# The samples' output product in four column groups of the array, with the residual and the final gain in that layout

### Which function is being tuned?

```python
h = rms_norm(x, norm_g)
u, g_pool, v_a, v_b, g_conv = split(h @ w_in)              # (.., 1024) @ (1024, 2560)
pool_out = silu(g_pool) * (pool_mix(pooled(u_ext)) * pool_scale)
c = silu(layer_norm(causal_dwconv(v_ext, dw_w) + dw_b))
conv_out = silu(g_conv) * (c @ pw_w + pw_b)
y = x + concat([pool_out, conv_out]) @ w_out               # (.., 1024) @ (1024, 1024)
y = y * rsqrt(mean(y * y, -1) + 1e-6) * final_g
```

### What does the change do?

The samples' output product is done by 32 matmuls of 256 columns in place of 16 of 512: column quarter j of W_out goes to partitions 32j to 32j+31 of one bank. The residual rows and `final_g` come in that layout from a new packed input (128 x 640 floats, which lies where `XH` was), together with a block matrix of four by four 32 x 32 identities. The squares then give four partial sums for each row; one f32 matmul with the block matrix, behind tile 8's product, adds them and puts the total on all four partitions. The epsilon is added on VectorE, the root taken on GpSimd, the scale done behind tile 9's additions, and the samples' output has the shape 128 x 256, put back in order by the host.

```diff
+    hp_d = din("hpack", (128, 640))
...
-    ys_d = dout("ys", (32, 1024))
+    ys_d = dout("ys", (128, 256))
...
         XH, o = at(o, "XH", (64, 1024), F32)
+        HPK = at(o - 4096, "HPK", (128, 640), F32)[0]
+        XHR, FGH, BLK = HPK[:, 0:256], HPK[:, 256:512], HPK[:, 512:640]
...
+        def pe_out_h():
+
+            b = bank('oh')
+            pe.wait_ge(d_wout, 0)
+            for e_ in range(8):
+                if e_ < 4:
+                    lh = MIXPH[:, e_, :]
+                    pe.wait_ge(mixph, 0)
+                else:
+                    lh = MIXCH[:, e_ - 4, :]
+                    pe.wait_ge(mixch, e_ - 4)
+                for j in range(4):
+                    ins = pe.run(nc.tensor.matmul, PSB_[b][32 * j:32 * j + 32, 0:256], lhsT=lh,
+                                 rhs=WOUT[:, e_, 256 * j:256 * j + 256], start=e_ == 0, stop=e_ == 7)
+            done(ins, 'oh')
+
+        def pe_sum_h():
+            b = bank('hs')
+            pe.wait_ge(osq, 'h')
+            done(pe.run(nc.tensor.matmul, PSB_[b][:, 0:1], lhsT=BLK, rhs=STAT[:, 66:67], start=True, stop=True), 'hs')
...
                 if p == 7:
-                    pe_out('h', 0)
-                    pe_out('h', 1)
+                    pe_out_h()
+                if p == 8:
+                    pe_sum_h()
...
+        def act_osq_h():
+            act.wait_ge(xadd, 'h')
+            act.wait_ge(osq, 7)
+            osq.inc(act.run(nc.scalar.activation, out=JUNKB[:, 0:256], in_=XHR, func=AF.Square, scale=1.0 / 32.0,
+                            accum_out=STAT[:, 66:67]), 'h')
...
                 if p == 7:
-                    act_osq('h')
+                    act_osq_h()
...
+        def dve_add_h():
+            landed(dve, 'oh')
+            dve.wait_ge(d_hp, 0)
+            xadd.inc(dve.run(nc.vector.tensor_tensor, out=XHR, in0=PSB_[where['oh']][:, 0:256], in1=XHR, op=ALU.add), 'h')
+
+        def dve_eps_h():
+            landed(dve, 'hs')
+            heps.inc(dve.run(nc.vector.tensor_scalar, out=STAT[:, 67:68], in0=PSB_[where['hs']][:, 0:1],
+                             scalar1=EPS_RMS, scalar2=None, op0=ALU.add), 0)
+
+        def dve_fin_h():
+            dve.wait_ge(ors, 'h')
+            xfin.inc(dve.run(nc.vector.scalar_tensor_tensor, out=XHR, in0=XHR, scalar=STAT[:, 67:68], in1=FGH,
+                             op0=ALU.mult, op1=ALU.mult), 'h')
...
                 if p == 7:
-                    dve_add('h', 0)
-                    dve_fin(7)
-                    dve_add('h', 1)
-                    before = 'h'
+                    dve_add_h()
+                if p == 8:
+                    dve_eps_h()
+                if p == 9:
+                    dve_fin_h()
...
+        def pool_oroot_h():
+            pool.wait_ge(heps, 0)
+            ors.inc(pool.run(nc.gpsimd.tensor_tensor, out=STAT[:, 67:68], in0=STAT[:, 67:68], in1=NEGH[:, 0:1],
+                             op=ALU.pow), 'h')
...
-                if p == 7:
-                    pool_oroot('h')
+                if p == 8:
+                    pool_oroot_h()
...
             for ch in range(3):
                 sp_wtab(ch)
+            sp.wait_ge(hg, 'h')
+            d_hp.inc(sp.run(nc.sync.dma_start, out=HPK[:], in_=hp_d), 0)
             sp_shuffle(1)
...
-                if p == 7:
-                    sp_y('h')
+                if p == 9:
+                    sp.wait_ge(xfin, 'h')
+                    d_ys.inc(sp.run(nc.sync.dma_start, out=ys_d, in_=XHR), 0)
```

More of the change, by code:

```diff
@@ L262, in emit_program @@
         d_yl = {(p, hf): sig("d_yl%d%d" % (p % 2, hf), 16) for p in (NPH - 2, NPH - 1) for hf in range(2)}
-        d_ys, d_st = sig("d_ys", 16), sig("d_st", 16)
+        d_ys, d_st, d_hp = sig("d_ys", 16), sig("d_st", 16), sig("d_hp", 16)
+        heps = sig("heps")
         const, idb, one, gb, cast_d, cast_p = [
@@ L282, in taken @@
             kind, key = (unit, 0) if isinstance(unit, str) else (unit[0], unit[1:])
-            if kind in ('uh', 'lnh', 'vbh', 'vah', 'gph', 'pmh', 'gch', 'lth'):
+            if kind in ('uh', 'lnh', 'vbh', 'vah', 'gph', 'pmh', 'gch', 'lth', 'oh', 'hs'):
                 return {'uh': (uh, 'halo'), 'lnh': (lnzh, 0), 'vbh': (thh, 0), 'vah': (vh, 0), 'gph': (sgph, 0),
-                        'pmh': (mixph, 0), 'gch': (sgch, 0), 'lth': (lnoth, 0)}[kind]
+                        'pmh': (mixph, 0), 'gch': (sgch, 0), 'lth': (lnoth, 0), 'oh': (xadd, 'h'), 'hs': (heps, 0)}[kind]
             if kind in ('gain', 't'):
@@ L328, in stat @@
             return STAT[:, c:c + 1]
-        def xr_of(p):
-            return XH[0:32, :] if p == 'h' else XR[p % 6][:]
         def wait_win(e, m):
@@ L491, in pe_out @@
         def pe_out(p, nh):
-            n = 32 if p == 'h' else 128
-            b = bank(('o', p, nh))
+            b, q, pq = bank(('o', p, nh)), p // 4, p % 4
             pe.wait_ge(d_wout, 0)
             for e_ in range(8):
[L496 to L501, removed]
-                else:
[L503 to L510, removed]
+                if e_ < 4:
+                    lh = PL[:, e_, p, :]
+                    pe.wait_ge(mixp, (q, e_))
+                else:
+                    lh = MIXC[q % 2][:, e_ - 4, pq * 128:(pq + 1) * 128]
+                    pe.wait_ge(mixc, (q, e_ - 4))
+                ins = pe.run(nc.tensor.matmul, PSB_[b][:], lhsT=lh, rhs=WOUT[:, e_, nh * 512:(nh + 1) * 512],
                              start=e_ == 0, stop=e_ == 7)
             done(ins, ('o', p, nh))
+        def pe_out_h():
+            b = bank('oh')
+            pe.wait_ge(d_wout, 0)
+            for e_ in range(8):
+                if e_ < 4:
+                    lh = MIXPH[:, e_, :]
[11 more added lines that the diff above has]
+            done(pe.run(nc.tensor.matmul, PSB_[b][:, 0:1], lhsT=BLK, rhs=STAT[:, 66:67], start=True, stop=True), 'hs')
         def tensor_program():
@@ L757, in act_osq @@
             if p:
-                act.wait_ge(osq, 7 if p == 'h' else 'h' if p == 8 else p - 1)
-            osq.inc(act.run(nc.scalar.activation, out=JUNKB[0:n, :], in_=xr_of(p), func=AF.Square, scale=1.0 / 32.0,
-                            accum_out=stat(p, 2)[0:n, :]), p)
+                act.wait_ge(osq, 'h' if p == 8 else p - 1)
+            osq.inc(act.run(nc.scalar.activation, out=JUNKB[:], in_=XR[p % 6][:], func=AF.Square, scale=1.0 / 32.0,
+                            accum_out=stat(p, 2)), p)
         def lcol(p):
@@ L1112, in dve_add @@
         def dve_add(p, nh):
-            unit, xr = ('o', p, nh), xr_of(p)
-            n = 32 if p == 'h' else 128
+            unit, xr = ('o', p, nh), XR[p % 6][:, nh * 512:(nh + 1) * 512]
             landed(dve, unit)
[L1116 to L1122, removed]
+            dve.wait_ge(d_xr[p % 6], p)
+            xadd.inc(dve.run(nc.vector.tensor_tensor, out=xr, in0=PSB_[where[unit]][:], in1=xr, op=ALU.add), (p, nh))
         def dve_fin(p):
-            n, xr = 32 if p == 'h' else 128, xr_of(p)
+            xr = XR[p % 6][:]
             dve.wait_ge(ors, p)
@@ L1128, in dve_fin @@
             dve.wait_ge(xadd, (p, 1))
-            xfin.inc(dve.run(nc.vector.scalar_tensor_tensor, out=xr, in0=xr, scalar=stat(p, 3)[0:n, :],
-                             in1=FGB[0:n, :], op0=ALU.mult, op1=ALU.mult), p)
+            xfin.inc(dve.run(nc.vector.scalar_tensor_tensor, out=xr, in0=xr, scalar=stat(p, 3), in1=FGB[:],
+                             op0=ALU.mult, op1=ALU.mult), p)
+        def dve_add_h():
[10 more added lines that the diff above has]
+                             op0=ALU.mult, op1=ALU.mult), 'h')
         def dve_xf(p, hf):
@@ L1281, in pool_oroot @@
         def pool_oroot(p):
-            n = 32 if p == 'h' else 128
-            ss, r = stat(p, 2)[0:n, :], stat(p, 3)[0:n, :]
+            ss, r = stat(p, 2), stat(p, 3)
             pool.wait_ge(osq, p)
@@ L1286, in pool_oroot @@
             pool.wait_ge(oeps, p)
-            ors.inc(pool.run(nc.gpsimd.tensor_tensor, out=r, in0=ss, in1=NEGH[0:n, 0:1], op=ALU.pow), p)
+            ors.inc(pool.run(nc.gpsimd.tensor_tensor, out=r, in0=ss, in1=NEGH[:, 0:1], op=ALU.pow), p)
+        def pool_oroot_h():
+            pool.wait_ge(heps, 0)
+            ors.inc(pool.run(nc.gpsimd.tensor_tensor, out=STAT[:, 67:68], in0=STAT[:, 67:68], in1=NEGH[:, 0:1],
+                             op=ALU.pow), 'h')
         def pool_oroot_halves(p):
@@ L1384, in sp_y @@
             sp.wait_ge(xfin, p)
[L1385 to L1388, removed]
+            d_y[p % 6].inc(sp.run(nc.sync.dma_start, out=yp_d[p], in_=XR[p % 6][:]), p)
         def sync_program():
@@ L1548 @@
     )
+    fgh = np.repeat(np.asarray(inp['final_g'], np.float32).reshape(4, 256), 32, axis=0)
+    blk = np.tile(np.eye(32, dtype=np.float32), (4, 4))
     in_maps = []
@@ L1556 @@
             xh[32:64] = xpr[b, 2048 - 32:2048].reshape(2, 16, 1024).transpose(1, 0, 2).reshape(32, 1024)
+        hp = np.concatenate([xh[0:32].reshape(32, 4, 256).transpose(1, 0, 2).reshape(128, 256), fgh, blk], axis=1)
```

(4 more changed lines are left out.)

### Where does the old version spend its time?

How to read it: one execution, slowest core, us unless ns; L and a number is a source line. 1 busy time by engine, 2 the same in 40 slices (tenths; PEclk the granted TensorE clock), 3 DMA queues, 4 the chain that set the end, 5 groups by cost and what they waited for, 6 DMA issues and landing times.

```text
span 277.9 us, 4607 instructions; the slowest of 8 cores (274.9 to 277.9 us)
## 1 busy us (share of the span) xinstructions
PE 256.3 (92%) x1768; PEld 140.5 (51%) x1768; DVE 177.1 (64%) x288; ACT 153.7 (55%) x271; POOL 57.4 (21%) x106
## 2 busy tenths in 40 slices
PE   4389998879999999999999799999999999999991
PEld 1178457547644454444666454545544544454440
DVE  1551255166399999999976564357573765657883
ACT  1455278767822468753299826825706542354374
POOL 0325633284400010006000002102201210121231
PEclk9999999997999999999999999999999999999997
DMA  5999999500399873539995019031426543445235
GB/s 105 332 302 326 338 303 341 180 0 4 91 135 193 194 126 114 77 114 195 132 144 114 0 38 343 21 132 75 151 78 226 170 143 143 164 157 212 92 151 226
DMA packets 23096, 44.37 MB, mean 160 GB/s; under 512 B 9665, under 2 KB 13377, under 8 KB 22946
## 3 DMA queue, kind: packets, MB, share of 16 engines
q1 hardware_dynamic: 21298, 38.90, 45.1%
q0 software_dynamic: 1488, 4.85, 10.9%
q10 hardware_dynamic: 288, 0.33, 0.3%
HBM read 38.00 MB, written 10.93 MB: 176 GB/s over the span
## 4 chain that ended last, share of the span: by engine, by line
PE 75%; DMA 8%; ACT 5%; DVE 3%; POOL 3%; issue 2%; SPq 2%; ACTq 0%; DVEq 0%
PE PS L50 75%; DMA STG<-w_in 5%; DMA VS<-cconv 3%; POOL STAT L50 3%; SPq L50 2%; DVE XR L50 2%; ACT HT L50 1%; ACT JUNKB L50 1%; ACT LNOT L50 1%; DVE HG L50 1%; ACT HG L50 1%; DVE XH L50 1%; POOL VS L50 0%; ACT WT L50 0%; ACT XF L50 0%
## 5 line engine op out<-in xcount | busy, mean ns | idle before, releaser
L50 PE MATMUL PS<-HT,WIN 128*128 128x512 bf16 (+1 forms) x832 | 148.3, 334 | 3.1 <-ACT HT L50 1.8
L50 PEld LDWEIGHTS PS<-HT,WIN 128*128 128x128 bf16 x832 | 71.8, 100 | 67.4 <-ACT HT L50 2.6
L50 ACT ACTIVATE JUNKB<-XR 128x1024 bf16<-128x1024 f32 (+1 forms) x20 | 17.7, 886 | 46.6 <-DVE XR L50 46.6
L50 POOL TENSOR_SCALAR STAT<-STAT 128x1 f32<-128x1 f32 (+2 forms) x34 | 12.8, 376 | 104.5 <-ACT JUNKB L50 73.3
L50 DVE TENSOR_TENSOR XR<-PS,XR 128x512 f32<-128x512 f32 x32 | 22.0, 688 | 19.2 <-PE PS L50 19.1
L50 ACT ACTIVATE WT<-WTAB,PP 128x384 bf16<-128x384 f32 x64 | 33.8, 604 | 0.0
L50 PE MATMUL PS<-WOUT,PL 128*128 128x512 bf16 x128 | 32.9, 379 | 0.0
L50 PE MATMUL PS<-WOUT,MIXC 128*128 128x512 bf16 x128 | 32.8, 379 | 0.0
L50 DVE SCALAR_TENSOR_TENSOR HG<-XA,STAT,GB 128x1024 bf16<-128x1024 f32 x16 | 20.5, 1284 | 15.2 <-POOL STAT L50 15.0
L50 ACT ACTIVATE HT<-PS 128x1024 bf16<-128x1024 bf16 x16 | 16.4, 1023 | 11.3 <-PE PS L50 11.3
L50 ACT ACTIVATE HG<-XA 128x1024 bf16<-128x1024 f32 x16 | 16.9, 1054 | 10.3 <-DMA XA<-xp 8.6
(11 more groups left out here) (104 smaller groups left out, 266.5 us busy)
## 6 DMA issues: line engine op xcount, KB each, us to landing
XA<-xp SPq DMA_DIRECT2D x16, 512.0 KB, 15.8
XR<-xp SPq DMA_DIRECT2D x16, 512.0 KB, 3.4
STG<-w_in SPq DMA_DIRECT2D x12, 512.0 KB, 17.0
yp<-XR SPq DMA_DIRECT2D x12, 512.0 KB, 2.7
vdram<-VST SPq DMA_DIRECT2D x4, 520.0 KB, 4.1
VS<-vdram SPq DMA_DIRECT2D x4, 520.0 KB, 5.5
WIN<-w_in POOLq DMA_DIRECT2D x2, 1024.0 KB, 20.5
WOUT<-w_out POOLq DMA_DIRECT2D x1, 2048.0 KB, 20.0
```

Source lines behind the costliest of these rows:

```text
L50: ins = fn(*args, **kw)
```

### How long did it take before?

| | before |
|---|---|
| median of 3 runs | 277.8 us (277.72 to 278.41) |
| the profiled execution's own time | 278.99 us |
| span of its slowest core (core 5) | 277.9 us |
| spans of the eight cores | 274.9 to 277.9 us |
| PE busy | 256.3 us (92%) |
| DVE busy | 177.1 us (64%) |
| ACT busy | 153.7 us (55%) |
| POOL busy | 57.4 us (21%) |
| chain that ended last, by engine | PE 75%, DMA 8%, ACT 5%, DVE 3%, POOL 3% |

### What happened to the run time?

Run time went down by 1.0%.

The changed kernel takes 275.37 us (median of 6 runs, 274.89 to 275.89) beside 278.21 us of the kernel before (6 runs, 277.72 to 278.6): ratio 0.990 with a 95% interval of 0.988 to 0.992, that is 2.8 us, and 2.3 to 3.3 us by the interval. The profiled execution took 274.89 us, with a span of 273.8 us on its slowest core (core 6).

A forecast was written before the change was run, and what follows sets the result against it. The prediction took TensorE to bound the output phase and summed 277.8 - 2.4 (product) + 0.2 (f32 matmul) - 0.1 (wait) to about 275.5 us. It forecast 275.6 us, range 274.9 to 277.6.

The forecast's parts named there:

- TensorE bounds the output phase: Output phase, 200 to 277 us: TensorE sets the time, its only listed wait 0.3 us, so what it sheds should reach the end.
- The product at 1.2 us: Samples' output product on TensorE: 3.56 us falls to 1.2 us through most of the column groups' overlap, saving 2.4 us.
- The new f32 matmul for the row sums at 0.2 us: Output phase on TensorE: the added one-column f32 matmul costs about 0.2 us; the square it waits for is ready well before.
- The wait for the last layer norm goes, worth 0.1 us: Last quarter, TensorE's listed 0.3 us wait: probably goes as the samples' final scale no longer delays tile 8's addition; 0.1 us subtracted.
- The extra load of 0.33 MB is harmless: Loads before the output phase: the extra 0.33 MB falls long before that phase; no term in the sum.
- The way to the other side: Samples' product: groups run one after another and 32 weight loads show at 0.025 us each, giving 278.8 us; slower had chance 0.06.

### Why was the prediction right?

It forecast 275.6 us and 275.37 us was measured. That the two lie 0.2 us apart is in part luck: its sum saved 2.3 us from the 277.8 us of three runs, while 2.8 us were saved from the 278.21 us of six. The main cause of the measured 2.8 us is the overlap of the four column groups in the samples' output product: 3.56 us became 0.99 us of TensorE. That it is the overlap, and not the smaller matmuls, was shown by running the same 32 half-width matmuls in a single group, where the product took 3.60 us. That TensorE's time reaches the last tile was shown by the changed kernel with only the order of its groups altered: product times of 0.99, 1.44 and 2.34 us gave 85.75, 86.2 and 87.1 us from tile 0's first output matmul to tile 15's last one with `PL`, one for one; with the slowest of these orders the whole kernel took 276.9 us.

- TensorE bounds the output phase, so what it sheds counts in full: right. All eight cores lost about 2.9 us between tile 0's first output matmul and tile 15 (88.7 to 85.75 us), and after the change TensorE has no listed wait there.
- The product at 1.2 us: right in kind, somewhat high. It measured 0.99 us, close to the floor of eight steps of 0.11 us, so the four groups overlap nearly fully. The Trainium skill (TensorE: Matmul & The Clock Gate, Part 3) gives 2.38 times for three groups; this trace, with four groups and half the width each, shows 3.56 / 0.99 = 3.6 times, which includes the ends.
- The new f32 matmul for the row sums at 0.2 us: it cost 0.14 us, and the square it needs was done at about 236.4 us, 1.7 us before it started (238.08 us).
- The wait for the last layer norm goes, worth 0.1 us: the mechanism was right, its size was the mis-sized term of the sum. It was listed with 0.28 us, and removing it gave 0.49 us (3.94 to 3.45 us for the last pointwise product). Moving the samples' final scale behind tile 9's additions, with the product as it was, removed the wait and 0.5 us of the stretch. The scale had waited for its root on GpSimd and so held up tile 8's second addition by about 0.6 us; from there it passed through tile 8's square and root, its scale, tile 9's addition and square to the layer norm on ScalarE.
- The extra load of 0.33 MB is harmless: nothing in the runs speaks against it. It was issued between 74.5 and 90.7 us, by core, long before the output phase, and TensorE's one wait between 85 and 180 us, 1.5 us for the convolution's weights, is the same on all cores of both kernels.
- The way to the other side, groups one after another with their weight loads in the open: it did not come. Even eight matmuls of one group in a row before the next group cost only 2.34 us, since neighbouring groups ran into each other, and in a single group the 32 loads stayed hidden (3.60 us).

The sum of the terms was too small: it saved 2.3 us, where the kernel's time fell by 2.8 and the distances in the trace by 2.92 us. Of these 0.62 us the wait is 0.39, the product 0.17 and the f32 matmul 0.06. The kernel's time is a blunter measure than the distances: the start of the output phase differs by about 3 us between cores in either kernel, and none of that was traced to the change.

### What carries over to other kernels?

A product with 32 stationary columns uses one of four column groups that can work side by side (3.60 us in one group here, 0.99 us in four). Where the engine bounds the phase, spread its output columns over the four groups, with the group as the innermost loop, and take the time from the distance of starts. A small tile's late step in an in-order stream delays whatever stands behind it: a scale of only 32 rows held up the next tile's addition by 0.6 us here and TensorE by 0.5 us. Look at what stands behind each wait, and put the waiting step where its operand is ready. Where the matmuls before a listed wait have modelled ends, as here, the list can show too little of it (0.28 us for 0.49); the distance between the starts around it is the price.

### What did the runs show of the hardware?

TensorE ran matmuls of different column groups side by side although they were not neighbours in the program: with all eight matmuls of one group ahead of the next group in the program, the first matmul of group 1 started 0.01 us behind the fifth of group 0, ahead of that group's sixth to eighth. So even a poor order gave 2.34 us where a single group took 3.60 us. The total says the same: if every matmul started no earlier than the one ahead of it in the program, and one group took 0.11 us a step as it does alone, that order would need 8 + 3 x 7 = 29 steps of 0.11 us, 3.1 us by this estimate. What sets how far ahead a matmul may run was not tested. The Trainium skill (TensorE: Matmul & The Clock Gate, Part 3) says that matmuls start strictly in program order; the records here, 235.12 us for group 1's first and 235.22 us for group 0's sixth, differ, and the measurement decides. The same section's list of what overlaps says that weight loads overlap running matmuls only where the row group differs, while its text ahead of the list also lets a load into the background weight buffer go ahead; all 32 loads here use the same rows, and the product of 32 loads and matmuls still took 0.99 us, so the list's rule does not hold here.
